# A two-block model on one core: tokens chosen by halves and merged, expert weights in tiles of 1024 columns, low terms of every fourth tile shared by two engines

## The diff under test

The affinities lie as 32 rows of 512 (both halves of the tokens for each expert). VectorE makes the same 16 rounds on them; the sorted list of the second half is reversed, all lists are transposed, and a maximum of first against reversed second gives the 128 best of both, with their tokens chosen by a compare. Tiles of gate and up are 1024 columns by 256 rows, and so the hidden chunks are 1024 columns, two in place of four. The low part of every fourth tile is made by VectorE (first half) and GpSimd (second half), and the others by VectorE alone; the matmuls go by k, and the second k waits for both. The turns of the hidden chunks and the next expert's inputs stand later in the order, with the inputs' low part in a step of its own.

```diff
         self.h2 = [self.view(H2T + 1024 * i, T) for i in range(2)]
+
         self.work = self.view(47104, T)[0:NE, :]
+        self.halves_of = self.view(47104, T // 2)[0:2 * NE, :]
         self.aff = self.view(TOPK + 416, TT * NE).rearrange("p (t e) -> p t e", t=TT)
-        self.best = self.view(TOPK, CAP)[0:NE, :]
-        self.which = self.view(TOPK + 128, CAP).bitcast(U32)[0:NE, :]
-        self.which_f = self.view(TOPK + 256, CAP)[0:NE, :]
+        self.best = self.view(TOPK, CAP)[0:2 * NE, :]
+        self.which = self.view(TOPK + 128, CAP).bitcast(U32)[0:2 * NE, :]
+        self.which_f = self.view(TOPK + 256, CAP)[0:2 * NE, :]
+        self.best_back = self.view(TOPK + 672, CAP)[0:2 * NE, :]
+        self.which_back = self.view(TOPK + 800, CAP)[0:2 * NE, :]
+        self.choice = self.view(TOPK + 928, 8 * NE)
+        self.of_first, self.token = self.view(TOPK + 1056, NE), self.view(TOPK + 1072, NE)
         self.gate, self.index = self.view(TOPK + 384, NE), self.view(TOPK + 400, NE).bitcast(U32)
...
     pe.wait_ge(*at("logits"))
-    turns(pe, m, [(m.bank(0)[:, t * NE:(t + 1) * NE], m.work[:, t * P:(t + 1) * P]) for t in range(TT)]
+
+    place = lambda t: 2 * (t % (TT // 2)) + t // (TT // 2)
+    turns(pe, m, [(m.bank(0)[:, place(t) * NE:(place(t) + 1) * NE], m.work[:, t * P:(t + 1) * P]) for t in range(TT)]
           ).then_inc(*pe.done("logits_turned"))
     pe.hold(0, 1, "logits_shifted")
     pe.wait_ge(*at("affinity"))
-    pe.claim(0, 2)
-    turns(pe, m, [(m.bank(0, T)[0:NE, t * P:(t + 1) * P], m.aff[:, t, :]) for t in range(TT)]
-          ).then_inc(*pe.done("affinity_turned"))
-    pe.hold(0, 2, "affinity_rows")
+    pe.claim(0)
+    turns(pe, m, [(m.bank(0)[0:2 * NE, t * P:(t + 1) * P], m.aff[:, 2 * t:2 * t + 2, :].rearrange("p s e -> p (s e)"))
+                  for t in range(TT // 2)]).then_inc(*pe.done("affinity_turned"))
+    pe.hold(0, 1, "affinity_rows")
     pe.claim(2)
     pe.wait_ge(*at("which_float"))
-    turns(pe, m, [(m.bank(2)[:, 0:NE], m.best), (m.bank(2)[:, NE:2 * NE], m.which_f)]
-          ).then_inc(*pe.done("choice_turned"))
+    turns(pe, m, [(m.bank(2)[:, 2 * n * NE:2 * (n + 1) * NE], choice) for n, choice in enumerate(
+        (m.best, m.best_back, m.which_f, m.which_back))]).then_inc(*pe.done("choice_turned"))
     pe.hold(2, 1, "routed")
...
         dve.wait_ge(*dve.turn)
-        dve.e.max(m.best[:, eight], m.work).then_inc(*dve.done("best", r))
-        dve.wait_ge(*dve.turn)
-        dve.e.max_index(m.which[:, eight], m.best[:, eight], m.work).then_inc(*dve.done("which", r))
-        dve.wait_ge(*dve.turn)
-        dve.e.match_replace(m.work, m.best[:, eight], m.work, NEG).then_inc(*dve.done("taken", r))
+        dve.e.max(m.best[:, eight], m.halves_of).then_inc(*dve.done("best", r))
+        dve.wait_ge(*dve.turn)
+        dve.e.max_index(m.which[:, eight], m.best[:, eight], m.halves_of).then_inc(*dve.done("which", r))
+        dve.wait_ge(*dve.turn)
+        dve.e.match_replace(m.halves_of, m.best[:, eight], m.halves_of, NEG).then_inc(*dve.done("taken", r))
     dve.wait_ge(*dve.turn)
+    dve.e.tensor_copy(m.best_back, m.best[:, ::-1]).then_inc(*dve.done("turned_back", 0))
+    dve.e.tensor_copy(m.which_back, m.which[:, ::-1]).then_inc(*dve.done("turned_back", 1))
     dve.e.tensor_copy(m.which_f, m.which).then_inc(*dve.done("which_float"))
+
+
     dve.wait_ge(*at("choice_turned"))
-    dve.e.tensor_copy(m.gate, m.bank(2)[:, 0:NE]).then_inc(*dve.done("gate_columns"))
-    dve.e.tensor_copy(m.index, m.bank(2)[:, NE:2 * NE]).then_inc(*dve.done("routed"))
+    dve.e.tensor_copy(m.choice, m.bank(2, 8 * NE)).then_inc(*dve.done("routed"))
+    first, second = m.choice[:, 0:NE], m.choice[:, 3 * NE:4 * NE]
+    first_token, second_token = m.choice[:, 4 * NE:5 * NE], m.choice[:, 7 * NE:8 * NE]
+    dve.wait_ge(*dve.turn)
+    dve.e.tensor_tensor(m.gate, first, second, ALU.max).then_inc(*dve.done("gate_columns"))
+    dve.e.tensor_tensor(m.of_first, first, second, ALU.is_ge).then_inc(*dve.done("of_first"))
+    dve.e.tensor_scalar(second_token, second_token, float(T // 2), None, ALU.add).then_inc(*dve.done("token", 0))
+    dve.wait_ge(*dve.turn)
+    dve.e.tensor_tensor(m.token, first_token, second_token, ALU.subtract).then_inc(*dve.done("token", 1))
+    dve.wait_ge(*dve.turn)
+    dve.e.tensor_tensor(m.token, m.token, m.of_first, ALU.mult).then_inc(*dve.done("token", 2))
+    dve.wait_ge(*dve.turn)
+    dve.e.tensor_tensor(m.index, m.token, second_token, ALU.add).then_inc(*dve.done("index_columns"))
...
 EXPERT_TILES = 24
+WIDE_CHUNK = 2 * BANK
...
     x, at = divmod(n, EXPERT_TILES)
     if at < 16:
-        w = m.ins[("expert_w_gate", "expert_w_up")[at % 4 // 2]][0][x]
-        r = at % 2 * BANK
-        return feature_tile(w[r:r + BANK, :], at // 4 * BANK, BANK), 4
+        w = m.ins[("expert_w_gate", "expert_w_up")[at % 8 // 4]][0][x]
+        r = at % 4 * 2 * P
+        return feature_tile(w[r:r + 2 * P, :], at // 8 * WIDE_CHUNK, WIDE_CHUNK), 2
     r = (at - 16) * 2 * P
     return feature_tile(m.ins["expert_w_down"][0][x][r:r + 2 * P, :], 0, D), 2
 
 
-def low_lane(n):
-
-    return "pool" if n % 8 == 7 else "dve"
+def low_shared(n):
+
+    return n % 4 == 3
+
+
+def low_expert_done(m, lane, n):
+    lane.wait_ge(*m.at("expert_low_dve", n))
+    if low_shared(n):
+        lane.wait_ge(*m.at("expert_low_pool", n))
 
 
 def sp_expert_weight(m, sp, n):
     if n >= 8:
-        sp.wait_ge(*m.at(f"expert_low_{low_lane(n - 8)}", n - 8))
+        low_expert_done(m, sp, n - 8)
     src, k = expert_weight(m, n)
     sp.e.dma_start(tiled(m.staged[n % 8], k), src).then_inc(*sp.landing(f"expert_in_{n % 8}", n))
 
...
 
-    if low_lane(n) == lane.name:
+    first, last = (T, 2 * T) if lane.name == "pool" else (0, T if low_shared(n) else 2 * T)
+    if lane.name == "dve" or low_shared(n):
+        part = m.expert_w[n % 3][:, first:last]
         lane.wait_ge(*m.at("expert_high", n))
-        lane.e.tensor_tensor(m.expert_w[n % 3].low, m.staged[n % 8], m.expert_w[n % 3].high.bitcast(F32), ALU.subtract
+        lane.e.tensor_tensor(part.low, m.staged[n % 8][:, first:last], part.high.bitcast(F32), ALU.subtract
                              ).then_inc(*lane.done(f"expert_low_{lane.name}", n))
 
 
 def expert_order(part):
 
     for x in range(NE):
-        for c in range(FF // BANK):
+        for c in range(FF // WIDE_CHUNK):
             for n in range(2):
-                for r in range(2):
-                    part("weight", x, 4 * c + 2 * n + r + 3)
-            part("hidden", x, c)
-            if c:
-                part("turn", x, c - 1)
+                for r in range(4):
+                    part("weight", x, 8 * c + 4 * n + r + 3)
+                    if c and not n and r in (1, 2):
+                        part("turn", x, r - 1)
+                part("hidden" if n else "gate", x, c)
         for c in range(8):
-            if c == 2:
+            if c in (1, 2):
+                part("turn", x, c + 1)
+            if c == 4:
                 if x + 1 < NE:
                     part("inputs", x + 1, 0)
                 if x + 2 < NE:
                     part("gather", x + 2, 0)
-            if c == 4:
-                part("turn", x, 3)
+            if c == 5 and x + 1 < NE:
+                part("inputs_low", x + 1, 0)
             part("weight", x, 16 + c + 3)
         part("out", x, 0)
 
...
 def pe_turn_hidden(m, pe, x, c):
     b = 4 + c % 2
     pe.claim(b)
-    pe.wait_ge(*m.at("hidden", x, c))
+    pe.wait_ge(*m.at("hidden", x, c // 2))
     turns(pe, m, [(m.bank(b)[:, k * P:(k + 1) * P], m.hid[:, (4 * c + k) * P:(4 * c + k + 1) * P]) for k in range(4)]
           ).then_inc(*pe.done("hidden_turned", x, c))
     pe.hold(b, 1, "hidden_low", x, c)
...
     for x in range(NE):
         i = x % 2
-        for c in range(FF // BANK):
+        for c in range(FF // WIDE_CHUNK):
             for n in range(2):
-                b = 2 * (c % 2) + n
-                pe.claim(b)
-                for r in range(2):
-                    t = EXPERT_TILES * x + 4 * c + 2 * n + r
-                    w = m.expert_w[t % 3].rearrange("p (k n) -> p k n", k=4)
-                    pe.wait_ge(*at(f"expert_low_{low_lane(t)}", t))
+                b = 2 * n
+                pe.claim(b, 2)
+                for r in range(4):
+                    t = EXPERT_TILES * x + 8 * c + 4 * n + r
+                    w = m.expert_w[t % 3].rearrange("p (k n) -> p k n", k=2)
                     pe.wait_ge(*at("inputs_low", x))
-                    products(pe, m.bank(b), [(m.xsT[i][:, 4 * r + k, :], w[:, k, :]) for k in range(4)],
-                             first=(r == 0), last=(r == 1)).then_inc(*pe.done("expert_mm", t))
-                pe.hold(b, 1, "hidden" if n else "hidden_gate", x, c)
-            if c:
-                pe_turn_hidden(m, pe, x, c - 1)
+                    for k in range(2):
+                        if k == 0:
```

(57 more changed lines are left out.)

## The program it belongs to

```python
def moe_expert_choice(h, router_w, w_gate, w_up, w_down):
    B_, T, _ = h.shape
    cap = CAPACITY_FACTOR * T // N_EXPERTS
    aff = jax.nn.softmax((h @ router_w).astype(jnp.float32), axis=-1)
    gate, idx = lax.top_k(jnp.swapaxes(aff, 1, 2), cap)
    bidx = jnp.arange(B_)[:, None, None]
    xs = h[bidx, idx]
    hid = jax.nn.silu(jnp.einsum('becd,edf->becf', xs, w_gate)) * jnp.einsum('becd,edf->becf', xs, w_up)
    ye = jnp.einsum('becf,efd->becd', hid, w_down) * gate[..., None].astype(h.dtype)
    return jnp.zeros_like(h).at[bidx, idx].add(ye)
```

## Baseline

| what | value |
| --- | --- |
| time, median of 3 | 4043.38 us (4043.06 to 4044.38) |
| profiled execution: time, span | 4041.66 us, 4040.3 us |
| PE, DVE, ACT, POOL busy | 89%, 53%, 39%, 12% of the span |
| choosing of tokens, VectorE | about 1270 to 1333 us of the span |
| experts, first to last matmul | about 1341 to 2532 us |
| of that, 1400 to 2400 us: granted clock, DMA | 1.00 of full speed, 98% busy, 354 GB/s |
| matmuls of the experts, start to start | 0.23 us, twelve for a weight tile |
| 1 MB weight load, issue to landing | 7.6 to 8.5 us |

### Its profile

How to read it: one execution, slowest core, us unless ns; L and a number is a source line. 1 busy time by engine, 2 the same in 40 slices (tenths; PEclk the granted TensorE clock), 3 DMA queues, 4 the chain that set the end, 5 groups by cost and what they waited for, 6 DMA issues and landing times. The chain is left out here.

```text
span 4040.3 us, 38227 instructions
## 1 busy us (share of the span) xinstructions
PE 3582.8 (89%) x16036; PEld 2690.2 (67%) x16036; DVE 2129.4 (53%) x2204; ACT 1565.0 (39%) x1553; POOL 502.5 (12%) x278
## 2 busy tenths in 40 slices
PE   6999889999993699999999999488598999999997
PEld 2466664368841577777777777366477787787786
DVE  1055552231224788888888888455886243232332
ACT  2011102231101567767677677326675232121221
POOL 0020110000000122222222222002300010010010
PEclk8999999999997899999999999799899999999999
DMA  5100004112041699999999999300101111111111
GB/s 200 47 22 11 16 6 140 42 37 89 27 151 63 239 342 369 347 349 359 353 353 364 346 360 327 121 16 11 42 1 42 32 47 53 42 47 47 47 47 63
DMA packets 316172, 567.46 MB, mean 140 GB/s; under 512 B 14829, under 2 KB 115169, under 8 KB 316001
## 3 DMA queue, kind: packets, MB, share of 16 engines
q1 hardware_dynamic: 311392, 548.24, 38.0%
q0 software_dynamic: 4608, 16.78, 1.7%
HBM read 539.81 MB, written 25.17 MB: 140 GB/s over the span
## 5 line engine op out<-in xcount | busy, mean ns | idle before, releaser
L1515 DVE TENSOR_TENSOR expert_w_low<-arena,expert_w_high 128x2048 fp32r<-128x2048 f32 x336 | 842.6, 2527 | 198.0 <-ACT expert_w_high L1508 197.4
L1508 ACT ACTIVATE expert_w_high<-arena 128x2048 fp32r<-128x2048 f32 x384 | 734.4, 1917 | 387.3 <-PE psum L401 320.9
L401 PE MATMUL psum<-expert_w_high,xsT_high 128*128 128x512 f32 x1024 | 406.7, 397 | 45.9 <-POOL expert_w_low L1515 40.7
L401 PE MATMUL psum<-expert_w_high,xsT_low 128*128 128x512 f32 x1024 | 400.3, 391 | 0.0
L401 PE MATMUL psum<-expert_w_low,xsT_high 128*128 128x512 f32 x1024 | 400.2, 391 | 0.0
L2565 DVE TENSOR_TENSOR ffn_w_low<-arena,ffn_w_high 128x1024 fp32r<-128x1024 f32 x72 | 88.3, 1226 | 531.7 <-ACT ffn_w_high L2559 531.7
L414 PE MATMUL psum<-ident,arena 128*128 128x128 f32 (+2 forms) x1330 | 189.0, 281 | 148.0 <-DVE arena L1449 63.6
L1515 POOL TENSOR_TENSOR expert_w_low<-arena,expert_w_high 128x2048 fp32r<-128x2048 f32 x48 | 223.8, 4663 | 739.7 <-ACT expert_w_high L1508 739.7
L401 PE MATMUL psum<-h3T_high,ffn_w_high 128*128 128x512 f32 x768 | 301.1, 392 | 13.6 <-DVE arena L2664 7.3
L401 PE MATMUL psum<-h3T_high,ffn_w_low 128*128 128x512 f32 x768 | 300.7, 392 | 0.0
L401 PE MATMUL psum<-h3T_low,ffn_w_high 128*128 128x512 f32 x768 | 300.4, 391 | 0.0
(11 more groups left out here) (328 smaller groups left out, 6256.8 us busy)
## 6 DMA issues: line engine op xcount, KB each, us to landing
arena<-in_expert_w_gate SPq DMA_DIRECT2D x128, 1024.0 KB, 7.6
arena<-in_expert_w_up SPq DMA_DIRECT2D x128, 1024.0 KB, 7.9
arena<-in_expert_w_down SPq DMA_DIRECT2D x128, 1024.0 KB, 8.5
arena<-in_ada_w SPq DMA_DIRECT2D x12, 2048.0 KB, 10.4
arena<-in_w_up SPq DMA_DIRECT2D x48, 512.0 KB, 3.7
arena<-in_w_in SPq DMA_DIRECT2D x44, 512.0 KB, 3.8
arena<-in_w_down SPq DMA_DIRECT2D x24, 512.0 KB, 3.7
arena<-in_x SPq DMA_DIRECT2D x4, 1024.0 KB, 16.0
```

The lines of the kernel that those rows point to most:

```text
L401: mm = pe.e.matmul(out, x, y, start=(first and n == 0 and k == 0), stop=(last and n == len(pairs) - 1 and k == 2))
L1508: act.e.activation(m.expert_w[n % 3].high, m.staged[n % 8], ACT.Copy).then_inc(*act.done("expert_high", n))
L1515: lane.e.tensor_tensor(m.expert_w[n % 3].low, m.staged[n % 8], m.expert_w[n % 3].high.bitcast(F32), ALU.subtract).then_inc(*lane.done(f"ex ...
```

## A guess before measuring

VectorE was taken to bound the choosing of tokens and TensorE, at full clock with short waits, the experts. 4043.4 - 23.5 (choosing) - 21 (experts, 69 - 48) = 3999 us, between 3965 and 4025.

## Measured

New time over old: 1.011, so slower.

| kernel | median us | ratio to the kernel before, 95% interval |
| --- | --- | --- |
| before | 4043.23 | |
| after | 4088.12 (4085.51 to 4090.17) | 1.011 (1.0093 to 1.0128) |

The account below looks back on a forecast made before the run.

Parts of the forecast that it names:

- Choosing tokens by halves: Choosing of tokens, VectorE alone: 48 operations over 512 elements, 58.0 to 32.6 us, about 2 us given back, net -23.5 us.
- this wait at 2.85 us an expert: Experts, after the last up tile: TensorE stands before transposing the hidden chunk until high, low and multiply end, +45 us.
- +3 for the first chunk: Experts, first hidden chunk: TensorE has two tiles to do before its transposes, so it costs perhaps +3 us.
- with GpSimd making half a tile while VectorE makes the other: Experts, shared weight tiles: the low part comes within the two tiles (5.5 us) that the three buffers allow.
- 50 of waits for GpSimd: Experts: TensorE's waits of 1.2 us for each full tile of GpSimd, 50.4 us, go; 50 us taken back.
- 4 of refilling: Experts: some 4 us of refilling taken back along with the waits for GpSimd's full tiles.
- 15 at the inputs: Experts, behind the inputs: of TensorE's 19.2 us of waits for VectorE, 15 us go, the following tile now being shared.
- -69 + 48 = -21 us: Experts in all: 69 us of waits taken back, 48 us given back at the hidden multiply, a gain of 21 us.
- the milder rival at 4020 us: Experts: transfers, 98% busy, can give no more, so the experts gain nothing, 4020 us; no chance of its own given.
- The strongest slower case in the prediction: Experts: VectorE and GpSimd hold each other up, all 96 shared tiles stall, +54 for -54 us, about 4105 us; slower 0.06.
- the late multiply's 48 us: Experts: TensorE's waits for the hidden multiply, now 1024 columns: +45 us, and perhaps +3 us for the first chunk.

## Afterwards

### Why the prediction was wrong

The prediction was 3999 us, between 3965 and 4025, with 0.91 for faster; the kernel took 4088.12, 45 us more than before.

- **Choosing tokens by halves: right.** 25.4 us were to be saved in the 48 operations and 2 given back, 23.5 net. They fell from 58.0 to 32.3 us, and with this part alone the kernel was 22 us faster (ratio 0.9945).
- **The main cause of the outcome: the multiply of the second hidden chunk comes too late for the transposes that wait for it.** The prediction named this wait at 2.85 us an expert, +45 us, and +3 for the first chunk. The wait is 2.75 us, 44.0 us in all, and the first chunk has none. What the prediction put at nothing is what follows: TensorE's granted clock falls behind the wait in all 16 experts (0.72 over the next 5 us, 1.2 GHz for part of it). Four transposes then take 1.12 us for 0.60 and some matmuls start 0.43 us apart for 0.23, some 1.4 us an expert, 22 us by one expert of the trace (an estimate); in all, TensorE is busy 31 us longer for the same work, which also holds its restarts after more waits. With these transposes placed one down tile later (a down tile is a 1 MB weight tile of the down product), and nothing else changed, the kernel took 4018.96 us (ratio 0.9951 for 1.011): 64 us back, with 38 us fewer waits and 30 us less busy time in the experts.
- **The step that failed: "with GpSimd making half a tile while VectorE makes the other".** The prediction let the two halves of a shared tile be made side by side, each at its own length. Here their times add up. Where the prediction took back 69 us (50 of waits for GpSimd, 4 of refilling, 15 at the inputs), the waits for low parts went from 73.1 to 66.4 us. The timeline of the kernel after, beside the inputs of the next expert (L1547 is the low part of a weight tile, L1718 that of the inputs):

```profile
1944.15 1.23 DVE L1547 TENSOR_TENSOR expert_w_low<-arena,expert_w_high 128x1024 fp32r<-128x1024 f32 x1 [2.93 <-ACT expert_w_high L1538]
1944.20 3.43 POOL L1547 TENSOR_TENSOR expert_w_low<-arena,expert_w_high 128x1024 fp32r<-128x1024 f32 x1 [15.61 <-ACT expert_w_high L1538]
1945.29 3.43 DVE L1718 TENSOR_TENSOR xsT_low<-arena,xsT_high 128x1024 fp32r<-128x1024 f32 x1
...
1947.69 0.51 PE L407 MATMUL psum<-expert_w_high,hidT_high 128*128 128x512 f32 x1 [0.60 <-POOL expert_w_low L1547]
1948.64 4.48 DVE L1547 TENSOR_TENSOR expert_w_low<-arena,expert_w_high 128x2048 fp32r<-128x2048 f32 x2
1951.07 0.47 PE L407 MATMUL psum<-expert_w_high,xsT_high 128*128 128x512 f32 x1 [1.71 <-DVE expert_w_low L1547]
```

- GpSimd's half, 2.36 us when it starts first, takes 3.43 when VectorE's 1.23 us is in progress (2.2 + 1.23). VectorE's next instruction, 1.23 us by itself, then takes 3.43 as well, since it stands until GpSimd has ended. A shared low part is thus ready after 3.43 us, a whole one by VectorE after 2.29. The Trainium skill says in "SBUF — State Buffer", section "SBUF: two separate sides", that VectorE and GpSimd share a port pair as an exclusive lock, which a VectorE instruction with two SBUF inputs also takes against a GpSimd instruction that reads SBUF, and whichever starts first has it for the whole instruction; with at most one SBUF input, outside the modes that use both pairs, VectorE does not contend. The trace agrees on both: the low parts stretch as above, while VectorE's multiply, with one input in PSUM, took 1.22 us with a GpSimd instruction running beside its end, and that one took its 2.36 us.
- Three runs put a price on it. With the sharing alone put into the kernel before, it took 4053.1 us (ratio 1.003), where the step forecast 54 us less, 3989: the waits for low parts fell by 18 us, but TensorE was busy 25 us longer, at a mean clock of 0.98. With GpSimd making no low parts at all, the kernel before took 3972.67 us (0.9832), and the kernel after 4028.63 (0.9969). VectorE had the time: it was busy 165 of 200 us before, and one of its instructions stretched to about 4 us beside each whole tile of GpSimd. That was visible in the group of line L1515 before the change: mean 2.53 us, single ones 2.29.
- **The sum.** The experts were forecast at -69 + 48 = -21 us and came out at +70, a gap of 91 us. The recovery that did not come is 62 us of it (7 of 69), the longer busy time of TensorE 31 us, and the multiply's wait gives 4 back: 89 us. That transfers limit the experts, the milder rival at 4020 us, is not so: without GpSimd's low parts the kernel before moved 371 to 377 GB/s, for 352 to 357. A busy share of 98% was not the most that they could give.
- The strongest slower case in the prediction had the right engines, VectorE and GpSimd holding each other up, with the late multiply's 48 us beside it (about 4105 us, chance 0.06; its own terms give 4107). It came within 17 us of the measured time, but not by its terms: it had the waits for low parts double, where they stayed, and nothing for the clock.

With both edits to the kernel after, transposes later and no low parts on GpSimd, it took 3973.65 us: the gains of the two add to within 8 us (64 + 57 against 113). What is left of the change in the experts, wide tiles and their order, still costs 24 us against narrow tiles with all low parts on VectorE; it hides behind the two larger losses.

### What to carry to other kernels

Before half of an instruction is given to GpSimd, look in the trace whether VectorE's instructions stretch while GpSimd runs. A mean above the single length (2.53 for 2.29 us here) was the sign that the two take turns, and the share cost more than it relieved. When a chunk is made twice as wide, follow its last instruction through the fixed order of each engine: everything queued before it (here a high and a low part, 4.2 us) is latency for whoever consumes it next. Price a new wait of TensorE with the slower clock that may stand behind it, and try the consumer one tile later first: that was worth 64 us here, though it brought a shorter wait elsewhere.

### What the runs showed of the hardware that was not expected

The granted clock does not follow from the length of one wait alone. The clearest case is the kernel after with every low part on VectorE. The same wait of 2.75 us stands before the transposes in each of its 16 experts; four transposes behind it took 1.11 us in ten experts and 0.66 in six. One of each, with the windows of 6 us around:

```profile
1673.50 0.66 PE L420 MATMUL psum<-ident,arena 128*128 128x128 f32 x4 [2.75 <-DVE arena L1698]
1747.68 1.11 PE L420 MATMUL psum<-ident,arena 128*128 128x128 f32 x4 [2.75 <-DVE arena L1698]
```

```profile
1673.00:1679.00 6.00, 5.50 (x28) 4.63 (x29) 3.34 (x4) 2.64 (x3) 0.00 (x0) 1.00 1.03 411
1747.00:1753.00 6.00, 5.32 (x21) 4.48 (x22) 3.43 (x3) 0.90 (x2) 0.00 (x0) 0.72 1.03 410
```

With the sharing alone in the kernel before it fell behind a wait of 1.81 us, matmuls 0.43 us apart for about 3 us:

```profile
1936.00:1940.00 4.00, 4.00 (x11) 3.15 (x12) 4.00 (x3) 1.64 (x1) 2.28 (x1) 0.57 0.79 255
```

With the transposes later it did not fall behind one of 1.84 us, nor in the kernel after behind 1.71 us. What tells these apart was not tried. Its falls are the likely reason that the sharing alone is slower than before, TensorE being busy 25 us longer at a mean of 0.98, although its waits are shorter in total (53.0 for 70.6 us).
